# Order of the first gate, up and down products in the two feed-forward stages that follow a layer's closing norm

**Profile.** How to read it: one execution, slowest core, us unless ns; L and a number is a source line. 1 busy time by engine, 2 the same in 40 slices (tenths; PEclk the granted TensorE clock), 3 DMA queues, 4 the chain that set the end, 5 groups by cost and what they waited for, 6 DMA issues and landing times.

```text
span 2178.0 us, 39047 instructions
## 1 busy us (share of the span) xinstructions
PE 2125.9 (98%) x13582; PEld 1806.9 (83%) x13582; DVE 1520.7 (70%) x2388; ACT 1150.0 (53%) x1975; POOL 354.7 (16%) x451
## 2 busy tenths in 40 slices
PE   8999999999999999999999999999999999899998
PEld 7888788888888788888888988888888777768886
DVE  6666976667667866666667757667766787677666
ACT  5445754455546654455545445546644554345445
POOL 1111111112111111122110002111111112301111
PEclk9999999999999999999999999999999999999999
DMA  7555445555555345545556545556555431115653
GB/s 254 198 188 180 132 134 200 182 189 177 189 193 186 103 155 202 186 168 198 183 200 225 172 164 185 184 199 236 170 197 185 165 138 51 61 69 197 198 184 121
DMA packets 104110, 375.53 MB, mean 172 GB/s; under 512 B 11696, under 2 KB 12208, under 8 KB 104016
## 3 DMA queue, kind: packets, MB, share of 16 engines
q1 hardware_dynamic: 104016, 374.24, 50.8%
HBM read 373.15 MB, written 1.05 MB: 172 GB/s over the span
## 4 chain that ended last, share of the span: by engine, by line
PE 84%; DVE 9%; ACT 4%; issue 1%; POOL 1%; DMA 0%; SPq 0%; DVEq 0%; ACTq 0%; POOLq 0%
PE bank L865 27%; PE bank L869 14%; PE bank L187 12%; PE bank L188 12%; PE bank L189 12%; DVE w_lo L181 2%; ACT act L477 1%; DVE x L569 1%; DVE act L584 1%; ACT work L439 1%; PE bank L1135 1%; PE bank L2108 0%; DVE work L466 0%; ACT w_hi L174 0%; PE bank L2091 0%
## 5 line engine op out<-in xcount | busy, mean ns | idle before, releaser
L865 PE MATMUL bank<-act,w_hi 128*128 128x512 f32 x2816 | 704.3, 392 | 2.0 <-DVE act L584 1.7
L865 PEld LDWEIGHTS bank<-act,w_hi 128*128 128x128 f32 x2816 | 515.0, 188 | 105.4 <-DVE act L584 4.3
L777 DVE TENSOR_TENSOR w_lo<-raw,w_hi 128x1024 fp32r<-128x1024 f32 x432 | 502.9, 1220 | 3.3
L768 ACT ACTIVATE w_hi<-raw 128x1024 fp32r<-128x1024 f32 x432 | 425.0, 1050 | 2.4
L869 PEld LDWEIGHTS bank<-act,w_lo 128*128 128x128 f32 x2816 | 384.1, 190 | 27.6
L869 PE MATMUL bank<-act,w_lo 128*128 128x256 f32 x2816 | 392.5, 282 | 0.0
L835 DVE TENSOR_TENSOR work<-bank,work 128x256 f32<-128x256 f32 x176 | 74.8, 425 | 385.8 <-ACT work L795 385.8
L181 DVE TENSOR_TENSOR w_lo<-raw,w_hi 128x1024 fp32r<-128x1024 f32 x248 | 294.6, 1221 | 58.2 <-ACT w_hi L174 58.1
L810 POOL TENSOR_TENSOR work<-work,rb 128x256 f32<-128x256 f32 x176 | 129.7, 737 | 1042.1 <-DVE work L832 1040.3
L187 PE MATMUL bank<-w_hi,g_hi 128*128 128x512 f32 x704 | 277.2, 394 | 3.1 <-DVE g_lo L846 2.2
L188 PE MATMUL bank<-w_lo,g_hi 128*128 128x512 f32 x704 | 275.9, 392 | 0.0
(11 more groups left out here) (284 smaller groups left out, 2238.4 us busy)
## 6 DMA issues: line engine op xcount, KB each, us to landing
raw<-w_dram SPq DMA_DIRECT2D x680, 512.0 KB, 4.4
work<-rows_dram SPq DMA_DIRECT2D x13, 512.0 KB, 6.1
work<-rrows_dram SPq DMA_DIRECT2D x5, 512.0 KB, 4.2
x<-x_dram SPq DMA_DIRECT2D x2, 512.0 KB, 3.9
out<-x SPq DMA_DIRECT2D x4, 256.0 KB, 2.1
work<-g_dram SPq DMA_DIRECT2D x1, 640.0 KB, 10.2
work<-dist_dram SPq DMA_DIRECT2D x2, 256.0 KB, 5.3
work<-ws_dram SPq DMA_DIRECT2D x1, 512.0 KB, 8.2
```

Source lines behind the costliest of these rows:

```text
L768: nc.scalar.activation(c.w_hi[:, n % RING, :], c.raw[:, n % RING, :], ACT.Copy).then_inc(c.hi_ready, 1)
L777: nc.vector.tensor_tensor(c.w_lo[:, n % RING, :], c.raw[:, n % RING, :], c.w_hi[:, n % RING, :].bitcast(F32), ALU.subtract).then_inc(c.lo_ ...
L865: nc.tensor.matmul(bank[:, :], c.w_hi[:, slot(m), k * P:(k + 1) * P], c.act[:, k, :, :], start=k == 0, stop=False)
```

**Timings so far.**

- median of three runs: 2180.68 us
- profiled execution, its own time: 2179.81 us
- its span in the trace: 2178.0 us
- TensorE busy: 2125.9 us, 98% of the span, 13582 matmuls
- VectorE busy: 1520.7 us, 70%
- ScalarE busy: 1150.0 us, 53%
- GpSimd busy: 354.7 us, 16%
- chain that ended last: TensorE 84%, VectorE 9%, ScalarE 4%
- granted TensorE clock: 0.998

**Task.**

```python
def rms_norm(x, g):
    y = x * lax.rsqrt(jnp.mean(x * x, axis=-1, keepdims=True) + NORM_EPS)
    return y * g

def swiglu_ffn(h, w_gate, w_up, w_down):
    return (jax.nn.silu(h @ w_gate) * (h @ w_up)) @ w_down

# first block, l = 0, 1
    x = x + 0.5 * swiglu_ffn(rms_norm(x, ffn1_norm[l]), ffn1_w_gate[l], ffn1_w_up[l], ffn1_w_down[l])
    ...
    x = x + 0.5 * swiglu_ffn(rms_norm(x, ffn2_norm[l]), ffn2_w_gate[l], ffn2_w_up[l], ffn2_w_down[l])
    x = rms_norm(x, post_norm[l])
# second block: begins with the same form, h + 0.5 * norm(swiglu(norm(h), w13, w2))
```

**Modification.** In the two stages behind a `post_norm`, TensorE now takes gate and up of step 1, then the two transposes of the scale without `keep_busy`, then gate and up of step 2, and then down of steps 0 and 1; from step 3 on the order is as before. The weight units of these stages are laid out in memory in the new order. ScalarE copies both halves of step 0 and splits unit 5 before it copies the scale, and VectorE makes both sums of step 0 before it splits unit 5; unit 6 is split in step 1. The other stages are as they were. Empty lines that the diff adds are left out.

```diff
@@ -407,8 +407,6 @@
 
         c, s = self.c, self.s
         for t in range(NT):
-            if self.post is not None:
-                keep_busy(c, pe, 2, c.bank[3])
             pe.wait_ge(s["root"].sem, s["root"].at(t + 1))
             last = self.nc.tensor.transpose(c.bank[1][:, t * P:(t + 1) * P],
                                             self.scale[:, t:t + 1].to_broadcast([P, P]), c.ident)
@@ -724,8 +722,12 @@
 
 
 
     nc = c.nc
     count = 3 * FT
+    late = join.post is not None
     first = join.take_units(count)
     down = [c.bank[i] for i in range(4)]
     gate = [c.bank[4], c.bank[5]]
@@ -742,6 +744,10 @@
     def gate_unit(t):
         return 3 * t - 1 if t else 0
 
+    def down_unit(f):
+        return 3 * f + (6 if late and f == 0 else 4)
     def used_value(i, m):
         return first + m + 1 if i is None else i * RING + (first + m + 1)
 
@@ -779,23 +785,39 @@
 
     def new_units(t):
 
-        units = (3 * t + 1, 3 * t + 2, 3 * t + 3) if t else ()
-        return units[1:] if t == 1 and join.post is not None else units
+        if late and t < 2:
+            return (5 + t,)
+        return (3 * t + 1, 3 * t + 2, 3 * t + 3) if t else ()
+    def gate_half(act, i, t):
+        act.wait_ge(c.unit_used, used_value(i, gate_unit(t)))
+        nc.scalar.activation(c.gate_sum[:, t % 2, :], gate[t % 2][:, S:2 * S],
+                             ACT.Copy).then_inc(s["half_copied"].sem, 1)
+    def make_silu(act, i, t):
+        act.wait_ge(s["gate_scaled"].sem, value("gate_scaled", i, t + 1))
+        nc.scalar.activation(c.silu[:, t % 2, :], c.gate_scaled[:, t % 2, :],
+                             ACT.Silu).then_inc(s["silu_ready"].sem, 1)
+    def up_half(act, i, t):
+        act.wait_ge(c.unit_used, used_value(i, gate_unit(t) + 1))
+        nc.scalar.activation(c.up_sum[:, t % 2, :], up[t % 2][:, S:2 * S], ACT.Copy).then_inc(s["half_copied"].sem, 1)
 
     def act_step(act, i, t):
-        p = t % 2
         hi_units(act, i, new_units(t))
-        act.wait_ge(c.unit_used, used_value(i, gate_unit(t)))
-        nc.scalar.activation(c.gate_sum[:, p, :], gate[p][:, S:2 * S], ACT.Copy).then_inc(s["half_copied"].sem, 1)
-        if t == 0 and join.post is not None:
+        gate_half(act, i, t)
+        make_silu(act, i, t)
+        up_half(act, i, t)
+    def scalar(act):
+        if late:
+            gate_half(act, None, 0)
+            up_half(act, None, 0)
+            hi_units(act, None, new_units(0))
             join.rows_out(act)
-        act.wait_ge(s["gate_scaled"].sem, value("gate_scaled", i, t + 1))
-        nc.scalar.activation(c.silu[:, p, :], c.gate_scaled[:, p, :], ACT.Silu).then_inc(s["silu_ready"].sem, 1)
-        act.wait_ge(c.unit_used, used_value(i, gate_unit(t) + 1))
-        nc.scalar.activation(c.up_sum[:, p, :], up[p][:, S:2 * S], ACT.Copy).then_inc(s["half_copied"].sem, 1)
-    def scalar(act):
-        act_step(act, None, 0)
+            make_silu(act, None, 0)
+        else:
+            act_step(act, None, 0)
         act_step(act, None, 1)
         with act.Fori(0, LOOPS) as i:
             act_step(act, i, 2)
@@ -827,20 +849,23 @@
 
     def dve_step(dve, i, t):
         p = t % 2
-        lo_units(dve, i, new_units(t))
+        if t or not late:
+            lo_units(dve, i, new_units(t))
         dve.wait_ge(s["half_copied"].sem, value("half_copied", i, 2 * t + 1, 2))
         nc.vector.tensor_tensor(c.gate_sum[:, p, :], gate[p][:, 0:S], c.gate_sum[:, p, :],
                                 ALU.add).then_inc(s["gate_made"].sem, 1)
         dve.wait_ge(s["half_copied"].sem, value("half_copied", i, 2 * t + 2, 2))
         nc.vector.tensor_tensor(c.up_sum[:, p, :], up[p][:, 0:S], c.up_sum[:, p, :],
                                 ALU.add).then_inc(s["product"].sem, 1)
+        if t == 0 and late:
+            lo_units(dve, i, new_units(t))
         dve.wait_ge(s["silu_scaled"].sem, value("silu_scaled", i, t + 1))
         dve.wait_ge(s["product"].sem, value("product", i, 3 * t + 1, 3))
         nc.vector.tensor_tensor(c.gated[:, p, :], c.silu_scaled[:, p, :], c.up_sum[:, p, :],
                                 ALU.mult).then_inc(s["product"].sem, 1)
         dve.wait_ge(s["product"].sem, value("product", i, 3 * t + 2, 3))
         if t >= 2:
-            dve.wait_ge(c.unit_used, used_value(i, 3 * (t - 2) + 4))
+            dve.wait_ge(c.unit_used, used_value(i, down_unit(t - 2)))
         nc.vector.tensor_copy(c.g_hi[:, p, :], c.gated[:, p, :]).then_inc(s["product"].sem, 1)
         dve.wait_ge(s["product"].sem, value("product", i, 3 * t + 3, 3))
         nc.vector.tensor_tensor(c.g_lo[:, p, :], c.gated[:, p, :], c.g_hi[:, p, :].bitcast(F32),
@@ -897,8 +922,6 @@
         if t >= 2:
             pe.wait_ge(s["gate_made"].sem, value("gate_made", i, t - 1))
         hidden(pe, i, m, gate[t % 2])
-        if t == 1 and join.post is not None:
-            join.spread_rows(pe)
         if t >= 2:
             pe.wait_ge(s["product"].sem, value("product", i, 3 * (t - 2) + 1, 3))
         hidden(pe, i, m + 1, up[t % 2])
@@ -918,13 +941,26 @@
                     last = by_low(m, bank, k)
                 if half.stop == KT:
                     last.then_inc(c.unit_used, 1)
-        if join.post is None:
+        if late:
+            hidden(pe, None, 2, gate[1])
+            hidden(pe, None, 3, up[1])
             join.spread_rows(pe)
-        pe_step(pe, None, 1)
-        with pe.Fori(0, LOOPS) as i:
-            pe_step(pe, i, 2)
-            pe_step(pe, i, 3)
-        pe_step(pe, None, FT - 2)
+            pe.wait_ge(s["gate_made"].sem, s["gate_made"].at(1))
+            hidden(pe, None, 4, gate[0])
+            pe.wait_ge(s["product"].sem, s["product"].at(1))
+            hidden(pe, None, 5, up[0])
+            add_down(pe, None, 0, 6, begin=True)
+            add_down(pe, None, 1, 7)
+            with pe.Fori(0, LOOPS) as i:
+                pe_step(pe, i, 3)
+                pe_step(pe, i, 4)
+        else:
+            join.spread_rows(pe)
+            pe_step(pe, None, 1)
+            with pe.Fori(0, LOOPS) as i:
+                pe_step(pe, i, 2)
+                pe_step(pe, i, 3)
+            pe_step(pe, None, FT - 2)
         pe_step(pe, None, FT - 1)
         unit_waited(pe, None, count - 1)
         pe.wait_ge(s["gated_ready"].sem, s["gated_ready"].at(FT))
@@ -3026,10 +3062,12 @@
         w[2 * k * P:2 * (k + 1) * P, n0:n0 + HALF].reshape(2, P, HALF).transpose(1, 0, 2)).reshape(P, UNIT)
 
 
-def units_ffn(gate, up, down):
+def units_ffn(gate, up, down, late=False):
     out = [unit_b(gate, 0), unit_b(up, 0)]
     for t in range(1, FT):
         out += [unit_b(gate, t * P), unit_b(up, t * P), down[(t - 1) * P:t * P, :]]
+    if late:
+        out[4:7] = out[5:7] + out[4:5]
     return out + [down[(FT - 1) * P:, :]]
 
 
@@ -3163,11 +3201,11 @@
 
     def ffn2_units(i, j):
         w13 = a["ffn_w13_2"][i, j]
-        return units_ffn(w13[:, :DFF], w13[:, DFF:], a["ffn_w2_2"][i, j])
+        return units_ffn(w13[:, :DFF], w13[:, DFF:], a["ffn_w2_2"][i, j], late=(i, j) == (0, 0))
 
     units = []
     for l in range(DEPTH):
-        units += units_ffn(a["ffn1_w_gate"][l], a["ffn1_w_up"][l], a["ffn1_w_down"][l])
+        units += units_ffn(a["ffn1_w_gate"][l], a["ffn1_w_up"][l], a["ffn1_w_down"][l], late=l > 0)
         units += mixer_units(a, l)
         units += units_ffn(a["ffn2_w_gate"][l], a["ffn2_w_up"][l], a["ffn2_w_down"][l])
     w_in = a["a_w_in_2"][0]
```

**After the run.** Run time stayed within half a per cent, down by 0.2%.

The changed kernel takes 2177.43 us (median of 20 runs, 2175.25 to 2180.78) against 2182.41 us for the kernel before (20 runs, 2179.17 to 2184.22). The ratio is 0.998 with a 95% interval of 0.9974 to 0.9986, so by the ratio the change saves 4.4 us, between 3.1 and 5.7; the two medians are 5.0 us apart. The forecast was 2175.7 us, 5.0 us less than before.

What follows compares the result with a forecast made beforehand. TensorE was taken to bound the kernel, working without a gap except around the scale. Down 1 ending at 512.3 against 514.79 gained 2.5 us a stage; two stages gave 5.0 us, so 2180.7 became 2175.7 us, range 2172.9 to 2179.0.

Steps and rivals of the forecast that it cites:

- The main cause: Two stages: real products replace the filler and fill both TensorE gaps around the scale; 2.5 us gained each, 5.0 us together.
- The scale came no sooner: Scale in each changed stage: it comes no sooner, since the two norms before it are untouched.
- The beginning of the sum: First stage: up of step 1 runs 496.27 to 499.05, then transposes and step 0's first sum hold TensorE until about 499.7.
- the new wait: TensorE before down 1: waits 1.5 us for VectorE to split down 1's weights, until 509.5.
- the chain to down 1: Step 1's sum moves from 505.70 to about 504.6, its parts ready at 508.3, weights split until 509.5; down 1 ends 512.3.
- The strongest way to the other side: ScalarE and VectorE work put ahead delays down 1's chain: 3.5 us late per stage, 2182.7 us; slower by over 0.2%: 0.03.

**Why the prediction was nearly right in the total and too high in the stages.**

The change puts gate and up of step 2 ahead of down 0 in two feed-forward stages, so that TensorE works where it waited for the tokens' scale and for down 0's input. The forecast was 2.5 us less in each stage, 5.0 us in all, 2175.7 us; measured were 2177.43 against 2182.41 us, 4.4 us less by the ratio (3.1 to 5.7).

**The main cause is this one, and it was forecast.** From its first gate product to gate of step 3 a stage took 27.2 us before (four stages in two traces) and 25.5 us after, in the three of four stages in which the clock held. That is 1.7 us a stage, 3.4 us of the 4.4. Moving the transposes behind up of step 1 and leaving the filler out, without gate and up of step 2 ahead, saved nothing: down 0 started 16.06 us into the stage against 16.09 us, the wait for it grew from 1.1 to 3.87 us, and the kernel took 2183.74 against 2181.30 us. The scale came no sooner, as forecast, and it took other products to fill the time.

**The beginning of the sum held.** The forecast placed the start of the new order from the trace of before, and it came so: up of step 1 at 496.3 us, the transposes at 499.07, gate of step 2 at 499.7. The place of the new wait, down 1, and what ends it, VectorE's split of its weights, were as forecast too.

**The term that was mis-sized is the chain to down 1.** The forecast had the sum of step 1 at 504.6 us and down 1 starting at 509.5, when its weights are split; these came at 505.27 and 510.21. It kept the time of step 0's product as it was before. But the change makes VectorE split unit 5 at 499.89 us, and GpSimd's first multiply by the scale, issued at 500.24 beside it, took 1.47 us instead of 0.74. That 0.73 us goes through silu, the second multiply and all that VectorE does in order behind it: the 2.5 us forecast for a stage, less 0.7, come within 0.1 of the 1.7 us measured. With the split put behind the product the multiply took 0.74 us again in both stages, which shows the cause; the stage then took 25.92 us, since two splits stood ahead of the sum of step 1 again. The Trainium skill, "SBUF — State Buffer", section "SBUF: two separate sides", says that a VectorE instruction with two inputs in SBUF and a GpSimd instruction that reads SBUF exclude each other: the one that starts first holds the shared ports to its end, and the other is blocked. The trace agrees: the split reads `raw` and `w_hi`, it ended at 501.11 us, and the multiply, which takes 0.74 us alone, ended 0.60 us later.

**The strongest way to the other side was there in small part.** The forecast named as a way to a slower kernel that the work put ahead would delay the chain to down 1 by 3.5 us; the delay was 0.7 us, by contention and not by queueing. ScalarE's split was over at 499.5 us, before the scale could be copied.

**The clock had no term in the sum.** In one of the four stages seen of the changed kernel, the granted clock fell to the lower level (0.53 over 989.9 to 993.1 us) about 1 us after the 1.79 us wait, and cost 1.42 us. With VectorE's split of unit 5 put back and the same wait, one of two stages had it. With a wait of 3.87 us (only the transposes moved), both had it; with filler in the wait, none of four; in the kernel before, whose waits there are 1.1 us and shorter, none of four. The Trainium skill, "TensorE: Matmul & The Clock Gate", "What's actually happening", has the clock set by how busy TensorE has recently been; the stages of these kernels agree, since the fall came more often the longer TensorE had waited. That the wait caused it is not shown: two of six stages against none of four can be chance. The loss is not what separates 3.4 us from the forecast, since the 3.4 us are those of stages without it. What it costs the whole kernel stays open: filler of eight passes in the wait left the time where it was (ratio 0.9981 with and without), but in that kernel's trace the clock fell three times in the second block's recurrence instead of once.

**The total came closer than the stages did.** The 3.4 us of two stages with the clock held lie inside the measured interval of 3.1 to 5.7 us. With the one fall counted, the stages gained 2.0 and 3.4 us in the two traces of the changed kernel, 2.7 us on average, which lies just under it. The traces show something more: the second block's recurrence, which the change doesn't touch, took 170.6 us in both traces of the changed kernel and 172.7 and 174.1 us in those of the kernel before. That is more than enough to make up what is missing, and it was in no step of the forecast. Its cause was not found. It is not the clock, which fell once there in each of the four traces. It doesn't follow the number of TensorE's instructions ahead of it either. With eight filler passes in the new wait of each stage they are as many as before, and TensorE was idle there for 15.4 us, against 16.0 to 16.2 us in the changed kernel and 17.5 and 19.0 us in the kernel before. With only the transposes moved they are as many as in the changed kernel, and the stretch took 172.3 us. So the forecast was 1.6 us too high where the code was changed, and code that it didn't consider was shorter by 2.1 to 3.5 us; as far as these traces show, that 5.0 us came so close to the total is luck.

**What to carry to other kernels.**

Where a wait was for a late value, leaving out filler and moving the value's consumer saved nothing here; independent work did, and the saving ended where a later product waited for its own input. Cost the chain behind it with what each moved instruction will run beside: a VectorE instruction with two SBUF inputs laid over a GpSimd one on the chain cost 0.73 us here, 30% of the expected gain. For differences of 0.2%, compare stretches of the trace in which code was changed, and then the stretches in which it was not: here the untouched ones moved by as much as the touched ones.

**What the runs showed of the hardware that was not expected.**

- A wait of 1.7 to 1.8 us on TensorE was followed by the lower clock in two of six stages, one of 3.9 us in two of two; it cost 1.4 to 2.4 us each.
- GpSimd's 128x256 multiply of 0.74 us took 1.47 us when issued 0.35 us into a VectorE split of 1.22 us.
- In untouched code, 3128 matmuls took 170.6 us in both traces of the changed kernel and 172.7 and 174.1 us in those of the kernel before, 172.3 us with only the transposes moved, 170.2 us with VectorE's split put back, 173.0 us with eight filler passes in the new wait of each stage, where the clock fell three times, and 176.8 us with twelve, where it fell four times.
